# Five products of constants in TensorE's waits between routing and experts

## The edit

A helper issues matrix products of the identity with 512 columns of constants that already lie in the core's memory. Three of them are put ahead of the wait for the gates and two ahead of the wait for the first gathered rows. They write bank 2 of the accumulation memory, which the first gate product later overwrites from its start; nothing reads what they write, and they signal nobody.

```diff
@@ -1273,8 +1273,14 @@
                     last = times_weights(5 + half, actT, FC, w_down_buf, blocks, slice(half * 512, (half + 1) * 512))
                 last.then_inc(down_mm, 1)
 
+            def keep_busy(count):
+                for _ in range(count):
+                    mm(ps[:, 2, :], ident, cst[:, 0:512], start=True, stop=True)
+
+            keep_busy(3)
             pe.wait_ge(gates_done, 1)
             tr(ps[0:2 * TILES, 6, 128:256], gates.rearrange("p c t -> p (c t)"), ident).then_inc(gates_turned, 1)
+            keep_busy(2)
             turn_rows(0, 0, 16)
             for n in range(NP):
                 gate_up(n)
```

## The computation

```python
x = x + mixed @ w_out[layer]
h = _rms_norm(x, norm_ffn[layer])
x = x + _hierarchical_moe(h, ...)
...
def expert_block(args):
    xb, e = args
    hb = jax.nn.silu(xb @ w_gate[e]) * (xb @ w_up[e])
    return hb @ w_down[e]
```

## Baseline

| | before |
|---|---|
| time, median of 3 | 1376.02 us (1374.48 to 1378.42) |
| profiled execution: time | 1375.6 us |
| profiled execution: span | 1373.8 us |
| TensorE busy with products | 1262.6 us (92%) |
| mean granted clock of TensorE | 0.966 |
| products of the experts (L1249) | 489.1 us in 2400, idle before them 11.0 us |

### Profiler output for the unedited kernel

The page is one execution under the profiler, slowest core; times in us unless marked ns, Lnnn a source line. Parts: engine busy times, 40 slices in busy tenths (PEclk is TensorE's granted clock), DMA queues, the critical chain, the costliest instruction groups (busy, mean ns, idle before and its releaser), DMA issues.

```text
span 1373.8 us, 16413 instructions
## 1 busy us (share of the span) xinstructions
PE 1262.6 (92%) x6254; PEld 638.6 (46%) x6254; DVE 494.7 (36%) x1154; ACT 245.9 (18%) x477; POOL 186.8 (14%) x175
## 2 busy tenths in 40 slices
PE   5999998998998888887999959999999999999884
PEld 3444473544445655665455544443333343344331
DVE  3069694223374666575144440312121211111000
ACT  5100033133203433343011110000000000000000
POOL 1000002422100000010000010211212222121112
PEclk9999999899999999999999969999999999999998
DMA  7010110010111101030552259999999999999981
GB/s 270 0 62 1 61 38 24 1 64 6 26 60 38 40 5 35 6 127 1 221 214 93 77 189 386 362 412 405 406 413 402 416 388 393 402 415 389 412 331 30
DMA packets 52188, 261.81 MB, mean 191 GB/s; under 512 B 22483, under 2 KB 22755, under 8 KB 39820
## 3 DMA queue, kind: packets, MB, share of 16 engines
q1 hardware_dynamic: 42684, 243.74, 43.9%
q0 software_dynamic: 9232, 16.82, 4.9%
q10 hardware_dynamic: 192, 0.18, 0.1%
HBM read 245.96 MB, written 28.88 MB: 200 GB/s over the span
## 4 chain that ended last, share of the span: by engine, by line
PE 52%; DMA 23%; issue 10%; DVE 7%; POOL 4%; DVEq 2%; ACT 1%; SPq 0%; POOLq 0%; ACTq 0%
PE ps L1249 14%; DMA out<-arena 12%; PE ps L954 10%; PE ps L1139 8%; PE ps L958 4%; DMA arena<-h_rows,arena 4%; PE ps L1085 3%; DMA arena<-in_ex_down 3%; DMA arena<-in_ex_gate 3%; PE ps L1116 2%; POOL arena L2099 2%; DMA arena<-gate_by_choice,arena 2%; PE ps L1101 2%; DVE arena L1567 1%; POOL arena L2095 1%
## 5 line engine op out<-in xcount | busy, mean ns | idle before, releaser
L1249 PE MATMUL ps<-arena 128*32 128x512 f32 (+2 forms) x2400 | 489.1, 599 | 11.0 <-DMA arena<-in_ex_up 5.1
L1249 PEld LDWEIGHTS ps<-arena 128*32 128x32 f32 (+2 forms) x2400 | 176.0, 134 | 290.9 <-issue 285.7
L958 PE MATMUL ps<-arena 128*128 128x512 f32 x384 | 173.8, 605 | 0.0
L954 PE MATMUL ps<-arena 128*128 128x512 f32 x320 | 137.6, 592 | 0.0
L1822 DVE TENSOR_TENSOR arena<-arena,ps 128x512 f32<-128x512 f32 x23 | 15.8, 689 | 287.7 <-PE ps L1249 287.7
L1139 PE MATMUL ps<-arena 128*128 128x512 f32 x256 | 112.8, 595 | 0.8 <-DVE arena L1604 0.8
L958 PEld LDWEIGHTS ps<-arena 128*128 128x128 f32 x384 | 72.6, 195 | 83.3 <-issue 81.7
L2173 POOL DMA_INDIRECT out<-arena x36 | 57.5, 1596 | 388.5 <-DMA out<-arena 189.8
L954 PEld LDWEIGHTS ps<-arena 128*128 128x128 f32 x320 | 60.7, 190 | 76.7 <-issue 76.7
L1828 DVE TENSOR_SCALAR arena<-ps,arena 128x1024 f32<-128x1024 f32 x23 | 29.5, 1285 | 150.3 <-PE ps L1249 144.0
L1139 PEld LDWEIGHTS ps<-arena 128*128 128x128 f32 x256 | 47.9, 190 | 55.8 <-issue 54.5
(11 more groups left out here) (298 smaller groups left out, 1134.6 us busy)
## 6 DMA issues: line engine op xcount, KB each, us to landing
arena<-in_ex_gate SPq DMA_DIRECT2D x32, 2048.0 KB, 28.2
arena<-in_ex_up SPq DMA_DIRECT2D x32, 2048.0 KB, 25.1
arena<-in_ex_down SPq DMA_DIRECT2D x32, 2048.0 KB, 28.5
arena<-in_w_in SPq DMA_DIRECT2D x5, 2048.0 KB, 7.9
arena<-in_x SPq DMA_DIRECT2D x16, 512.0 KB, 5.7
arena<-bias_by_distance SPq DMA_DIRECT2D x4, 1024.0 KB, 5.8
arena<-in_w_out SPq DMA_DIRECT2D x8, 512.0 KB, 7.5
out<-arena SPq DMA_DIRECT2D x8, 512.0 KB, 2.7
```

Source lines behind the costliest of these rows:

```text
L954: last = mm(ps[:, bank, :], w[:, k, col:col + P], hT[:, k, m * 512:(m + 1) * 512], **f)
L958: last = mm(ps[:, bank, :], hT[:, k, m * P:(m + 1) * P], w[:, k, 0:512], **f)
L1249: last = mm(ps[r0:r1, to, :], rowsT[:, k, r0:r1], weights[buf][:, k, cols], start=(k == 0), stop=(k == n_k - 1))
```

## Measured

Change in run time: -0.37%.

| | before | changed |
|---|---|---|
| time, median (lowest to highest) | 1377.26 us (1371.54 to 1380.70), 20 runs | 1372.29 us (1367.71 to 1376.12), 20 runs |
| ratio, 95% interval | | 0.9963 (0.9952 to 0.9974) |
| span of the profiled execution | 1373.8 us | 1372.4 us |
| first 32 records of expert products (L1249) | 16.37 us | 13.97 us |
| first eight transposes of gathered rows (L1236) | 1.97 us | 1.16 us |

The changed kernel is faster by 0.37%, by the means 1372.0 against 1377.1 us, 5.1 us less.

A forecast was written before the change was run, and what follows sets the result against it. Weight transfers were taken to fill the DMA engines for most of the expert stage, except 850 to 870 us. Of 3.3 us possible gain (1372.7 us), 1.5 us was likely: forecast 1374.5 us, range 1371.5 to 1377.5 us.

The forecast's parts named there:

- No wait gets shorter, the clock is all there is to gain: Between routing and experts, TensorE waits 3.93 us and 2.67 us on others; added products can change only its granted clock.
- A clock that is full when the rows come: From 819.99 us on, full clock would save 0.92 us in transposes and 2.40 us in first products: 3.3 us, thus 1372.7.
- It reaches the end: At 850 to 870 us DMA engines idled 3.6 us for TensorE's buffers, so 3.3 us passes to transfers nearly whole.
- The products fit into the waits: Before gates, three products take 1.3 to 2.6 of 3.93 us; before rows, two take 0.9 to 1.75 of 2.67 us.
- The clock is likelier than not still at half when the rows come: At the first gathered rows, gaps keep the clock at half, returning somewhat earlier in some executions; likely gain 1.5 us.

## Review

### Why the prediction was right in direction and too small in size

The forecast was 1374.5 us, in a range of 1371.5 to 1377.5 us, most likely within 0.3% of the time before; it named the granted clock as the only thing that could change. Measured were 1372.29 us against 1377.26 us, a ratio of 0.9963 (0.9952 to 0.9974), so a little past 0.3%, which had been given a chance of 0.15. In a second set of runs the same pair gave 1373.71 against 1376.08 us, 0.9980 (0.9961 to 0.9998).

**The main cause** is the clock that TensorE is granted when the first gathered rows arrive. With the five products it was full there, and the first 32 records of expert products took 13.97 us instead of 16.37 us, the eight transposes ahead of them 1.16 us instead of 1.97 us. The table has, for each kernel, two distances in its one trace, from the last routing product to the second turn of rows and to the last group of expert products, and the first 32 records. Its last two columns stand for all executions: the mean granted clock over the whole kernel, with that of the kernel before timed beside it in brackets, and the ratio of the times.

| kernel | to the second turn, us | to the last group, us | first 32 records, us | mean clock (before) | ratio of times |
|---|---|---|---|---|---|
| before | 26.28 | 536.50 | 16.37 | | |
| changed | 23.31 | 533.83 | 13.97 | 0.9708 (not on record) | 0.9963 (0.9952 to 0.9974) |
| changed, repeated | 23.08 | 533.53 | 13.97 | 0.9702 (0.9659) | 0.9980 (0.9961 to 0.9998) |
| two products ahead of each wait | 23.47 | 533.93 | 13.97 | 0.9687 (0.9671) | 0.9986 (0.9968 to 1.0003) |
| only the two ahead of the rows | 23.65 | 533.47 | 13.97 | 0.9675 (0.9671) | 0.9993 (0.9975 to 1.0011) |
| only the three ahead of the gates | 24.74 | 535.59 | 15.50 | 0.9669 (0.9671) | 1.0009 (0.9993 to 1.0025) |
| the five with 8 columns each | 26.55 | 536.43 | 16.57 | 0.9667 (0.9659) | 0.9999 (0.9983 to 1.0015) |
| no product, gates turned after the rows | 26.75 | 537.16 | 15.89 | 0.9659 (0.9671) | 1.0008 (0.9992 to 1.0025) |

Only the five full products raise the mean clock clearly and shorten the time clearly. The two products ahead of the rows had the clock back in their one trace; over their 12 executions the mean clock hardly rose, so that trace can't stand for all of them.

The five narrow products show that it is the work and not the presence of the instructions; the kernel that turned the gates late without a product, and gained nothing, shows that it is not the later transfer of the gates. That the two kinds of product, wide and narrow, began at the same half clock (0.38 us for the last routing product in both traces) makes their comparison a fair one. The Trainium skill, "TensorE: Matmul & The Clock Gate", section "What's actually happening", says of the gate that "the default state is throttled, and activity releases the throttle"; the traces agree, with 0.50 granted at 817 to 820 us before, while TensorE mostly waited, and 1.00 at 820 to 822 us once it worked through the waits.

Point by point:

- *No wait gets shorter, the clock is all there is to gain.* Right, as the narrow products and the late gates show.
- *A clock that is full when the rows come is worth 0.92 us in the transposes and 2.40 us in the first products, 3.3 us.* Right: 2.97 us and 3.20 us were saved up to the second turn of rows in two traces of the changed kernel.
- *It reaches the end, because the DMA engines had 3.6 us of idle time at 850 to 870 us that waited for TensorE.* Right: that idle time fell to 1.4 us, and to 1.7 us in the repeat, while it stayed at 3.3 us with the narrow products and at 3.4 us with the gates turned late. From the last routing product to the last group of expert products 2.67 us and 2.97 us were saved in the two traces of the changed kernel, and 2.16 us and 2.52 us are left at the end of the profiled span.
- *The products fit into the waits, at 0.44 us each at the full clock, so nothing starts later.* Wrong by a factor of two. The 13.97 us were divided by a count of 32, but those are 16 float32 products of two records each, so a product takes 0.87 us at full and about 1.7 us at half. The three took 5.32 us in a wait of 3.93 us, and the gates were turned 1.2 us late. No cost of that is seen: turning the gates after the rows gave a ratio of 1.0008 (0.9992 to 1.0025), which would leave room for 3.4 us, and the two kernels that turned the gates on time did no better than the changed one.
- *The clock is likelier than not still at half when the rows come, so 1.5 us is the likely gain.* This is the step that failed; the clock was full when the rows came in both traces of the changed kernel. The error in the duration feeds it: with products of half the length I saw gaps of 1.3 to 2.6 us before the gates and about 1 us before the rows. In the first trace TensorE has no gap of that size from 813.8 us to the transposes at 821 us, and the clock was full from within 817 to 820 us on. But the weight given to the gaps was off as well: in the repeat the products began at full clock and left waits of 1.15 and 1.08 us, near those foreseen, and the clock stayed full. Other waits did lose it (1.51 us behind the three products alone, 2.01 us behind the first two where two stood ahead of each wait), and the traces don't settle what decides.

Of the 5.1 us of the first comparison the traces explain about 3 us. The repeat gave 2.2 us by the means, with an interval that holds 3 us and 5 us (0.3 to 5.4 us, from 0.0002 and 0.0039 of 1376.08). Executions of one kernel differ by 9 us and more, and this scatter goes with the clock: of 35 executions of the kernel before, the ten shortest took 1371.4 us at a mean granted clock of 0.970, the ten longest 1379.2 us at 0.964. Part of it arises ahead of all that was changed, where the last routing product began at 813.49 us in one execution of the changed kernel and at 816.95 us in the other. That the surplus of 2 us is scatter is likely, but only argued.

### What to carry to other kernels

If TensorE waits for other engines just ahead of a long row of products, look at the granted clock behind the wait. Here it stayed at half for about 4.8 us of the first expert products (an estimate from their start at 822.79 us and from the 0.59 granted over 826 to 828 us), and these products took 2.4 us longer, half of that. Products on constants can buy it back if they leave TensorE little to wait. Fill all of the waits: three products that raised the clock and then left waits of 1.51 and 0.83 us gained nothing that could be timed, and filling the last wait alone brought the clock back in its one trace, with a ratio of 0.9993 (0.9975 to 1.0011) that shows no gain. Count the records that one product leaves in the trace before fitting it into a wait. Judge a 3 us change by distances inside the traces and by the mean granted clock of many executions, since 12 runs of this kernel leave about 2 us open on either side.

### What the runs showed of the hardware

- The clock can fall while TensorE is partly at work. With the three products alone it was full at 820 to 822 us and fell to half within 822 to 824 us, with 1.17 us of work in those two, around waits of 1.51 and 0.83 us. With two products ahead of each wait it fell near the end of 820 to 822 us (0.93 granted there, then 0.50), though the wait of 2.01 us had ended at 821.18 us. In the repeated run of the changed kernel waits of 1.15, 1.08 and 0.83 us left it full: the transposes took 1.16 us and the first 32 records 13.97 us.
- Two products alone took 3.62 us, and the clock was back before the 32 records that followed; the same two in the changed kernel, begun at the full clock, took 1.88 us.
- How long the half clock lasts differs between executions: with the clock at half when they began, the first 32 records took 15.50, 15.89, 16.37 and 16.57 us.
- A product of 8 columns is not free: six records took 1.45 us at half clock, 0.24 us each.
- The time of an execution follows its mean granted clock: 1371.4 us at 0.970 against 1379.2 us at 0.964, as the means of the ten shortest and the ten longest of 35 executions of one kernel.
- A float32 product of 128x512 leaves two records and takes 0.87 us at the full clock; three of them took 2.84 us there, with 5.32 us where the clock was mostly at half.
